# First feed-forward layer: its first weight pair multiplied with rows scaled by feature only, and a new order of the first transfers

### What does this kernel compute?

```
mod   = cond @ ada_w + ada_b            # shift, scale, gate of each layer, 1024 values each
r     = 1 / sqrt(mean(x*x over features) + eps)            # one value per token
h     = x * r * norm_g * (1 + scale) + shift
a, b  = split(h @ w_in)                 # 2 x 2816 columns
x     = x + 0.5 * gate * ((silu(a) * b) @ w_out)
```

### What was edited?

For the first layer too, the first pair becomes a `deferred_pair`, with `xs_hi` and `xs_lo` laid over the buffers of the scale blocks (transfers 4 to 7), and the second pair a `first_pair`. Its shift columns come in one run of 32 matmuls behind the pair's other products, and its mean of squares stays in front of the pair. `x` moves to the head of SyncE's queue; behind it come the scale blocks, with weight groups 0 and 1 after the third and the fourth of them, then the shift blocks, then weight groups 2 and 3. VectorE does the scale units first, forms the scale and `coef`, takes the reciprocal, writes the eight `scaled_low`, and then does the shift units, `split_shift` and `norm_rest`. ScalarE does the squares and the root first, then `hi` of groups 0 and 1, the eight `scaled_high`, `hi` of groups 2 and 3, and `h_high`. The dummy matmuls now wait for the root instead of the fourteenth unit.

```diff
-XS_NORMS = (1, 2, 3, 4, 5, 7, 8, 10)
-DEFERRED = (2, 3, 4, 5, 7, 8, 10)
+XS_NORMS = (0, 1, 2, 3, 4, 5, 7, 8, 10)
+DEFERRED = (0, 2, 3, 4, 5, 7, 8, 10)
+FIRST_ORDER = (4, 5, 6, 7, 0, 1, 2, 3)
...
 @block.sync
-            for c in range(R - 1):
+            sp.dma_start(x[:, :, :], xin).then_inc(const_landed, 16)
+            for j, k in enumerate(FIRST_ORDER):
+                sp.dma_start(first_raw[:, k, :, :], ada[2 * k:2 * k + 2].rearrange("a p d -> p a d")).then_inc(first_landed[k], 16)
+                if j in (2, 3):
+                    load(j - 2, None, 0)
+            for c in range(2, R):
                 load(c, None, 0)
-            for k in range(KT):
-                sp.dma_start(first_raw[:, k, :, :], ada[2 * k:2 * k + 2].rearrange("a p d -> p a d")).then_inc(first_landed[k], 16)
-            load(R - 1, None, 0)
...
 @block.scalar
-            act.dma_start(x[:, :, :], xin).then_inc(const_landed, 16)
             act.wait_ge(cond_landed, 16)
             act.activation(cond_row[:, :], cond_raw[:, :], ACT.Silu).then_inc(cond_ready, 1)
-            for c in range(LOOK):
+            act.wait_ge(const_landed, 48)
+            for k in range(KT):
+                square(0, k)
+            act.wait_ge(sq_used, KT)
+            act.activation(std[:, :], psum[7][:, :], ACT.Sqrt, bias=S("eps")).then_inc(std_ready, 1)
+            hi(0)
+            hi(1)
+            for k in range(KT):
+                scaled_high(0, k)
+            for c in range(2, LOOK + 1):
                 hi(c)
             for k in range(KT):
-                square(0, k)
-            norm(0, h_high, squared=KT)
+                act.wait_ge(xn_ready, k + 1)
+                h_high(0, k)
             ffn(0)
...
 @block.vector
+            def first_units(k):
                 dve.wait_ge(first_landed[k], 16)
-                if k == KT - 2:
-                    inverse_root(0)
                 for a in range(2):
                     u = 2 * k + a
                     dve.tensor_tensor_reduce(first_raw[:, k, a, :], first_raw[:, k, a, :], cond_row[:, :], 1.0, 0.0, ALU.mult, ALU.add,
                                              mod[:, u:u + 1]).then_inc(ada_used, 1)
+
+            dve.wait_ge(cond_ready, 1)
+            for k in FIRST_ORDER[:4]:
+                first_units(k)
+            dve.wait_ge(const_landed, 48)
+            dve.wait_ge(ada_used, KT)
+            dve.tensor_tensor(mod[:, KT:2 * KT], mod[:, KT:2 * KT], S("ada_b", KT, KT), ALU.add).then_inc(mod_ready, 1)
+            dve.wait_ge(mod_ready, 1)
+            dve.scalar_tensor_tensor(coef[:, 0, 0:KT], mod[:, KT:2 * KT], 1.0, S("norm_g", 0, KT), ALU.add, ALU.mult).then_inc(coef_ready, 1)
+            dve.wait_ge(coef_ready, 1)
+            inverse_root(0)
+            for k in range(KT):
+                scaled_low(0, k)
+            for k in FIRST_ORDER[4:]:
+                first_units(k)
             dve.wait_ge(ada_used, 2 * KT)
-            dve.tensor_tensor(mod[:, 0:2 * KT], mod[:, 0:2 * KT], S("ada_b", 0, 2 * KT), ALU.add).then_inc(mod_ready, 2)
-            scales(0)
+            dve.tensor_tensor(mod[:, 0:KT], mod[:, 0:KT], S("ada_b", 0, KT), ALU.add).then_inc(mod_ready, 1)
+            dve.wait_ge(mod_ready, 2)
+            split_shift(0)
             norm_rest(0, rooted=True)
...
 @block.tensor, deferred_pair
                     for g in range(2):
                         mm = pe.matmul(banks[g][:, :], whi[:, (c + g) % R, k, :], xs_lo[n][:, k, :], start=False, stop=k == GB - 1)
...
+                if n == 0:
+                    pe.wait_ge(shifts_ready, 1)
+                    for g in range(2):
+                        for k in range(GB):
+                            mm = shift_column(g, k, first=g == 0 and k == 0, last=g == 1 and k == GB - 1)
+                        mm.then_inc(pe_groups, 1)
...
-                if q:
-                    deferred_pair(SUB_NORM[q], psum[4:6], g0)
-                    first_pair(psum[2:4], g0 + 2, h_first)
-                else:
-                    first_pair(psum[0:2], g0, h_first)
-                for j in range(2 if q else 1, BODY):
+                deferred_pair(SUB_NORM[q], psum[4:6], g0)
+                first_pair(psum[2:4], g0 + 2, h_first)
+                for j in range(2, BODY):
                     tile(j, None)
...
-            pe.wait_ge(ada_used, 2 * KT - 2)
+            pe.wait_ge(std_ready, 1)
             keep_busy(5)
             ffn(0, 0)
```

More of the change, by code:

```diff
@@ L213, in build @@
     xs_lo = {}
-    for n, a, b in ((1, 64, 80), (2, 143.5, 159.5), (5, 107.5, 168), (8, 64, 80), (10, 148, 80)):
+    for n, a, b in ((0, 155.5, 171.5), (1, 64, 80), (2, 143.5, 159.5), (5, 107.5, 168), (8, 64, 80), (10, 148, 80)):
         xs_hi[n] = place(f"xs_hi{n}", a, [P, KT, T], F32R)
@@ L621, in square @@
                 s0 = tiles_before(SQ_NORMS, n)
-                if n == 0 and k == 0:
-                    act.wait_ge(const_landed, 48)
-                elif 0 < n < 8 or n == 10:
+                if 0 < n < 8 or n == 10:
                     act.wait_ge(x_ready, KT * (min(n, 8) - 1) + k + 1)
@@ L635, in scaled_high @@
                     act.wait_ge(decay_step, DECAY_STEPS)
-                act.wait_ge(x_ready, KT * (min(n, 8) - 1 - (n == 7)) + k + 1)
+                if n:
+                    act.wait_ge(x_ready, KT * (min(n, 8) - 1 - (n == 7)) + k + 1)
                 act.activation(xs_hi[n][:, k, :], x[:, k, :], ACT.Copy, scale=scale_of(n, k)).then_inc(xs_hi_ready, 1)
@@ L644, in norm @@
                         scaled_high(n, k)
-                act.wait_ge(ms_ready if n else sq_used, ALL_NORMS.index(n) if n else KT)
+                act.wait_ge(ms_ready, ALL_NORMS.index(n))
                 act.activation(std[:, :], psum[7][:, :], ACT.Sqrt, bias=S("eps") if n < 7 else S2("eps2")).then_inc(std_ready, 1)
@@ L665, in tile @@
                     t = FT * q + j
-                    if q == 0 or t > FT * q:
+                    if t > FT * q:
                         hi(g + LOOK, i, 2 * BODY)
@@ L671, in tile @@
                         act.wait_ge(u_mul, at(t - 1, i, BODY))
-                    if q and t == FT * q:
+                    if t == FT * q:
                         act.wait_ge(pair_scaled, 2 * DEFERRED.index(SUB_NORM[q]) + 1)
@@ L1225, in tile @@
                     t = FT * q + j
-                    if q and t == FT * q:
-                        dve.wait_ge(uhi_ready, t)
+                    if t == FT * q:
+                        if q:
+                            dve.wait_ge(uhi_ready, t)
                         scale_pair(n, (u32[:, 1, :], u32[:, 0, :]), (4, 5), g + 2)
@@ L1319, in _ @@
             dve.memset(one_col[:, :], 1.0).then_inc(setup_done, 1)
-            dve.wait_ge(const_landed, 48)
-            dve.wait_ge(cond_ready, 1)
-            for k in range(KT):
+            def first_units(k):
                 dve.wait_ge(first_landed[k], 16)
-                if k == KT - 2:
-                    inverse_root(0)
                 for a in range(2):
@@ L1851, in deferred_pair @@
                 pe.wait_ge(lo_ready, c + 2)
-                pe.wait_ge(x_ready, KT * (min(n, 8) - 1 - (n == 7)) + (7 if n in (5, 10) else 4))
-                if shifted:
+                if n:
+                    pe.wait_ge(x_ready, KT * (min(n, 8) - 1 - (n == 7)) + (7 if n in (5, 10) else 4))
+                if shifted and n:
                     pe.wait_ge(shifts_ready, DEFERRED.index(n) + 1)
@@ L1860, in deferred_pair @@
                         pe.matmul(banks[g][:, :], wlo[:, s, k, :], xs_hi[n][:, k, :], start=False, stop=False)
-                    if shifted:
+                    if shifted and n:
                         shift_column(0, k, first=k == 0)
-                    if k == 4:
+                    if k == 4 and n:
                         mean_square(6 if n == 7 else n)
@@ L1870, in deferred_pair @@
                         mm = pe.matmul(banks[g][:, :], whi[:, (c + g) % R, k, :], xs_lo[n][:, k, :], start=False, stop=k == GB - 1)
-                        if shifted and g:
+                        if shifted and n and g:
                             mm = shift_column(1, k, last=k == GB - 1)
-                        if k == GB - 1:
+                        if k == GB - 1 and n:
                             mm.then_inc(pe_groups, 1)
+                if n == 0:
[4 more added lines that the diff above has]
+                        mm.then_inc(pe_groups, 1)
             def mean_square(n):
@@ L1884, in tile @@
                     t = FT * q + j
-                    if j >= 2 and not (q and t == FT * q + 2):
+                    if j >= 2 and t != FT * q + 2:
                         pe.wait_ge(u_mul, at(t - 1, i, BODY))
```

### What does the profiler show before the change?

How to read it: one execution, slowest core, us unless ns; L and a number is a source line. 1 busy time by engine, 2 the same in 40 slices (tenths; PEclk the granted TensorE clock), 3 DMA queues, 4 the chain that set the end, 5 groups by cost and what they waited for, 6 DMA issues and landing times.

```text
span 3260.9 us, 44856 instructions
## 1 busy us (share of the span) xinstructions
PE 3190.9 (98%) x15400; PEld 2739.5 (84%) x15400; DVE 1999.6 (61%) x3051; ACT 1305.7 (40%) x1972; POOL 1370.6 (42%) x670
## 2 busy tenths in 40 slices
PE   6999999999999999999999899999999999999999
PEld 4888888888888888888887678999999998888887
DVE  5663376513654063611139668898768597888887
ACT  3222343323322142422234664246747483333333
POOL 3444435443544444444434434466334343223221
PEclk9999999999999999999999899999999999999999
DMA  6554335532554222222322103246899989999997
GB/s 260 187 199 157 121 111 202 197 110 84 200 197 157 97 91 97 91 97 96 105 91 76 60 20 123 94 153 219 305 340 317 333 288 345 353 346 343 351 343 259
DMA packets 219995, 620.71 MB, mean 190 GB/s; under 512 B 22624, under 2 KB 88416, under 8 KB 217312
## 3 DMA queue, kind: packets, MB, share of 16 engines
q1 hardware_dynamic: 89296, 324.76, 29.0%
q10 hardware_dynamic: 93712, 160.11, 14.0%
q0 software_dynamic: 36864, 134.23, 11.6%
HBM read 572.88 MB, written 46.14 MB: 190 GB/s over the span
## 4 chain that ended last, share of the span: by engine, by line
PE 37%; issue 36%; POOL 19%; DVE 6%; ACT 1%; DMA 1%; POOLq 0%; ACTq 0%; DVEq 0%
POOL wlo L562 18%; PE bank L1805 5%; PE bank L1806 5%; PE bank L1807 5%; PE bank L2293 5%; PE bank L2292 5%; PE bank L2291 5%; PE bank L2250 3%; DVE qrstd L1442 1%; PE bank L2113 1%; DMA x_back<-x_kept 0%; DVE is_pos L1695 0%; DVE prod L1698 0%; DVE cx L1464 0%; DVE chosen L1703 0%
## 5 line engine op out<-in xcount | busy, mean ns | idle before, releaser
L562 POOL TENSOR_TENSOR wlo<-raw,whi 128x1024 fp32r<-128x1024 f32 x382 | 988.6, 2591 | 1162.1 <-ACT whi L609 1161.3
L1805 PE MATMUL bank<-hhi,whi 128*128 128x512 f32 (+1 forms) x2672 | 992.0, 371 | 1.8 <-POOL wlo L562 1.8
L1807 PE MATMUL bank<-hhi,wlo 128*128 128x512 f32 (+1 forms) x2672 | 984.3, 368 | 0.0
L1806 PE MATMUL bank<-hlo,whi 128*128 128x512 f32 (+1 forms) x2672 | 984.3, 368 | 0.0
L609 ACT ACTIVATE whi<-raw 128x1024 fp32r<-128x1024 f32 x599 | 631.4, 1057 | 870.1 <-PE bank L1807 533.7
L1805 PEld LDWEIGHTS bank<-hhi,whi 128*128 128x128 f32 x2672 | 502.6, 188 | 67.5 <-issue 4.2
L1806 PEld LDWEIGHTS bank<-hlo,whi 128*128 128x128 f32 x2672 | 502.6, 188 | 65.1 <-issue 1.2
L1807 PEld LDWEIGHTS bank<-hhi,wlo 128*128 128x128 f32 x2672 | 502.2, 188 | 64.7
L1095 DVE CUSTOM_DVE_ANT_0 ada_raw<-ada_raw,cond_row 128x1024 f32<-128x1024 f32 x128 | 311.2, 2461 | 160.4 <-DMA ada_raw<-ada_dram 160.0
L1627 DVE TENSOR_TENSOR wlo<-raw,whi 128x1024 fp32r<-128x1024 f32 x217 | 265.4, 1223 | 154.4 <-ACT whi L609 154.0
L590 POOL DMA_INDIRECT ring<-u_rows_dram,cell_u x128 | 194.1, 1516 | 279.6 <-DVE dots L1639 262.7
(11 more groups left out here) (363 smaller groups left out, 4054.1 us busy)
## 6 DMA issues: line engine op xcount, KB each, us to landing
raw<-stream_dram SPq DMA_DIRECT2D x599, 512.0 KB, 3.3
ada_raw<-ada_dram ACTq DMA_DIRECT2D x128, 512.0 KB, 4.1
expert_acts<-act_out ACTq DMA_DIRECT2D x128, 192.0 KB, 4.7
act_in<-expert_acts ACTq DMA_DIRECT2D x128, 192.0 KB, 6.0
expert_weights<-spread ACTq DMA_DIRECT2D x16, 1024.0 KB, 13.2
g_ring<-expert_weights ACTq DMA_DIRECT2D x128, 128.0 KB, 5.3
first_raw<-ada_dram SPq DMA_DIRECT2D x8, 1024.0 KB, 18.3
x<-xin_dram ACTq DMA_DIRECT2D x1, 2048.0 KB, 4.3
```

The costliest lines, as they stand in the source:

```text
L562: pool.tensor_tensor(wlo[:, s, :, :], raw[:, s, :, :], whi[:, s, :, :].bitcast(F32), ALU.subtract).then_inc(lo_ready, 1)
L1805: pe.matmul(bank, whi[:, s, b, :], rhi, start=start, stop=False)
L1806: pe.matmul(bank, whi[:, s, b, :], rlo, start=False, stop=False)
L1807: return pe.matmul(bank, wlo[:, s, b, :], rhi, start=False, stop=stop)
```

### How fast was the old version?

| what | value |
|---|---|
| device time, median of 3 runs | 3260.61 us (3257.69 to 3263.5) |
| the profiled execution's own time | 3262.66 us |
| its span in the trace | 3260.9 us |
| TensorE busy | 3190.9 us, 98% of the span |
| VectorE, ScalarE, GpSimd busy | 1999.6, 1305.7, 1370.6 us |
| mean granted TensorE clock | 0.991 |

### What did the forecast say?

TensorE, busy throughout from 80 to 400 us, bounds the kernel, so its second pair's start counts: 52.2 + 7.85 = 60.05 against 54.02, 6.0 later. 3260.61 + 6.0 = 3266.6 us, range 3257 to 3271.

### What happened to the run time?

About level: a run takes 0.28% more time than it did.

The changed kernel takes 3269.54 us, median of 11 runs, against 3260.61 for the kernel before in 11 runs beside them. The ratio is 1.0028, 95% interval [1.002, 1.0035]: slower by 8.9 us (6.5 to 11.4), where 6.0 was forecast. The profiled execution took 3269.36 us, with a span of 3267.5.

A forecast was written before the change was run, and what follows sets the result against it.

The forecast's parts named there:

- The transfers: Loads at the start: 0.41 MB per us plus 1.0 landing; x at 10.05, last scale block at 21.55.
- Squares and root: ScalarE's work on x: 11.98 us from first square to root's end, so 10.05 to 22.05.
- Who waits for whom: VectorE and GpSimd ahead of `coef`: low parts hold up even eight-column additions, about 2.0 to 2.4 each; `coef` at 28.95.
- A run of eight keeps a low part out: VectorE's queued `scaled_low`: low parts of groups 2 and 3 wait until the 5.39 us run ends at 37.7.
- h at 52.2: First layer on VectorE: `shifts` ready and first tile of h starting at 52.2, against 41.38 before.
- rival 4: Low parts slip in beside VectorE's work: shifts at 42.9, second pair 7.7 us earlier, 3252.9; chance 0.05.
- Columns and clock together, 7.85: TensorE ahead of and in the second pair: 6.7 for 32 half-speed columns, 1.15 lost in the pair.
- What costs nothing: Behind the start: later `hi`, `lo`, `hlo` and `scale_pair` stay covered, the fourth pair's u by 6 us.
- Rival 1: Coefficients early on VectorE: `coef` at 24.4 by a later root or short operations passing; 2.9 less, 3263.7; chance 0.13.
- Rival 2: TensorE's clock comes back within the shift columns: 5.1 instead of 7.85, 3263.9; chance 0.15.
- Rival 3: Clock returns only 3.4 to 9 us into second pair: 8.4 to 11.2, 3267.2 to 3270.0; chance 0.27.

The follow-up runs named there:

- e2: Changed kernel with x moved back from SyncE's queue to ScalarE's; 3267.78 us, ratio 1.0023 to the kernel before.
- e3: Changed kernel with weight groups 0 and 1 loaded ahead of x and their high parts ahead of the squares; 3266.39 us, ratio 1.0012 to the kernel before.
- e4: Changed kernel with the low parts of weight groups 0 to 3 left out, GpSimd writing zeros instead; 3258.66 us, ratio 0.9996 to the kernel before.
- e1: Changed kernel with 18 more dummy matmuls between the first pair's products and the wait for the shifts; 3267.67 us, ratio 1.0014 to the kernel before.
- e9: Changed kernel with weight groups 0 to 3 loaded first, no added dummies, columns in one run; 3263.95 us, ratio 1.0013 to the kernel before.
- e5: Changed kernel with 18 more dummies, 12 shift columns in a run and 20 spread between the second pair's products; 3262.89 us, ratio 1.0016 to the kernel before.
- e8: Changed kernel with weight groups 0 to 3 first, 20 shift columns spread and 16 added dummies; 3256.9 us, ratio 0.9991 to the kernel before.
- e6: Changed kernel with weight groups 0 to 3 first, 20 shift columns spread and 14 added dummies; 3260.35 us, ratio 1.0005 to the kernel before.

### Why was the prediction right, and which terms were off?

The range held the time, and the way in which the change loses is the forecast's: low parts and the added `scaled_low` on VectorE eat the early start, and the columns at half speed come on top. The median is 2.9 above the 3266.6 forecast: the loss passed the 6.5 us up to which the forecast called it no change, so what came is its "slower", to which it gave 0.43. By its own steps:

- **The transfers.** Mis-sized. x in SyncE's queue was put at no cost; it made x 1.5 late (11.51 instead of 10.05) and the last scale block 1.7 (23.26 instead of 21.55). e2 undid just this and got 21.49 for the block; its squares began at 10.92, held by `mean_d` then.
- **Squares and root.** Mis-sized too, and by luck without effect: put at 11.98, they took 10.53 (11.51 to 22.04). That made up for the late x, and the first low part started at 23.07, as forecast (23.1).
- **Who waits for whom.** Held in sum, not in place. The later landings let the first two low parts fall on the last two scale units, where the additions behind them had been forecast. `coef` was there at 30.27 instead of 28.95. e2, with the landings of the forecast, showed the additions held for 2.11 and 2.26. The Trainium skill ("SBUF — State Buffer", Who interferes with whom) has the loser wait for the other's whole instruction, however short its own; these two durations agree.
- **A run of eight keeps a low part out.** Wrong for `scaled_low`, right for `hlo`. At 37.20 two low parts got into the run and stretched it to 9.67; at 60.21 one was kept out, took 5.78 and ended 2.3 after the run. The price is the same either way (4.3 on the run, 4.3 on two shift units in e3), so the sum did not feel it. Why one run lets a low part in and the other doesn't was not tried and stays open.
- **h at 52.2.** Measured 53.05. The +0.85 is small because two misses partly cancel: the last scale block came 1.7 later, and the four low parts cost 8.4 (e4) where the forecast has 9.3 (its 52.2 against the 42.9 of rival 4).
- **Columns and clock together, 7.85.** Mis-sized: 6.85 for the columns (6.7) and 1.48 lost in the second pair (1.15), with 0.13 ahead of the first column; from 53.05 that is 8.46. The clock stayed low for 9.8 us from the first column, not 9. It fell at 49.3 (a mean of 0.83 from 48 to 50), not near 45, still ahead of the columns. With the 0.85 above, the 6.0 becomes 7.5.
- **What costs nothing.** Held: no stall of TensorE behind the second pair, and 320.00 busy of 320.

The rivals. Rival 1 rested on a small margin and on short operations passing: the margin went the other way by the late transfers, and e2 refuted the second. Rival 2 fell: no column ran at the full clock, and in e1, where they found it, it fell as they ended. Rival 3 has the size that came: its lower bound was 8.4. But its condition, 3.4 us or more into the pair, was not met: it is the forecast's mechanism with the clock back a little later, 2.9 us into the pair instead of 2.3. In e2, e3 and e9 it came 5.7 to 6.1 us into it, well inside that rival's span. Rival 4 was met only by taking its low parts away: e4 had `shifts` at 44.7 and still ended level with the kernel before, since its columns and clock took 8.7 as well (44.64 to 51.63, and 1.72 in the pair).

Where the gain went is shown by the runs that undo one term each. Low parts cost 8.4 (e4), the clock 3.3 in the columns (e1) and 1.5 in the pair (gone in e5), the queue of x 1.9 at `shifts` (e2). They are not additive at the third pair, because `shifts` came earlier but the clock came back later in the second pair: e2, e3 and e9 lost 1.3 to 1.5 each that way. With the low parts and the clock undone (e8; x is still in SyncE's queue, behind 2 MB of weights) the new order is ahead by 1.7: the columns begin at 48.33, 5.7 ahead of the 54.02 at which the kernel before begins its second pair, and they add 4.0. The rest of the first pair's 12 us head start is gone by then: the second pair needs h, h needs all sixteen units, and the eight `scaled_low` stand in front of half of them. What e8 would gain with x in ScalarE's queue was not run.

### What carries over to other kernels?

Moving work ahead of a wait is worth what the work behind that wait gains: look for the next thing that waits for the same data, and for the operations added in front of it on the engine that sets the end. Where GpSimd and VectorE exclude each other, put GpSimd's pieces where VectorE still waits for a transfer. A run of tiny matmuls is priced by its weight loads at the clock it finds and at the one it leaves behind: from the first column to the third pair the changed kernel took 19.2 us, e1 16.2, and e5 and e8, with most columns spread between wide products, 14.9.

### What did the runs show that was not expected?

- TensorE's granted clock fell from 2.4 to 1.2 GHz while it was busy, at the end of a run of 32 two-column matmuls (e1: 1.00 up to 56, 0.50 from 58). With 20 of the columns spread between 512-column products it stayed at 1.00 (e5, e8), but fell all the same in e6.
- After a wait and a run of columns at 1.2 GHz, the clock came back 9.8 us after the first column in the changed kernel, 10.3 in e4, and 12.6, 12.6 and 12.9 in e2, e3 and e9. Once it had fallen under wide products it was back in 3.4 us (e1, 56.6 to 60.0; e6, 49.5 to 53.0).
- A two-column matmul takes 0.214 us at 1.2 GHz and 0.112 at 2.4, in a row with its weight load.
- With x in the queue of the constants and weights all queues together moved 2.40 MB by 9 us; with x in ScalarE's 2.80 (e2) and 2.79.
